# The next pass's h made in w_out from token-major row sums, with the seam's loads and banks rearranged

**Profile.** The page is one execution under the profiler, slowest core; times in us unless marked ns, Lnnn a source line. Parts: engine busy times, 40 slices in busy tenths (PEclk is TensorE's granted clock), DMA queues, the critical chain, the costliest instruction groups (busy, mean ns, idle before and its releaser), DMA issues.

```text
span 3363.9 us, 51049 instructions; the slowest of 8 cores (3324.7 to 3363.9 us)
## 1 busy us (share of the span) xinstructions
PE 3114.4 (93%) x17228; PEld 1485.3 (44%) x17228; DVE 1944.8 (58%) x4035; ACT 890.6 (26%) x1984; POOL 201.6 (6%) x332
## 2 busy tenths in 40 slices
PE   2567999999999999988999899999999999999996
PEld 1454444444444444433444445454444444444442
DVE  7666766556354636546448376557453735537368
ACT  2445255540141021131112135551141011010121
POOL 1510000000000000000000000000000000000000
PEclk9878999999999999989999899999999999999998
DMA  9983667889765564564455942426524444444444
GB/s 193 215 224 94 108 107 117 143 152 176 120 101 91 94 134 106 109 149 93 88 117 93 242 94 51 76 48 143 105 44 77 87 77 86 79 79 85 83 77 125
DMA packets 63675, 377.04 MB, mean 112 GB/s; under 512 B 6592, under 2 KB 14784, under 8 KB 27712
## 3 DMA queue, kind: packets, MB, share of 16 engines
q0 software_dynamic: 37584, 267.67, 46.5%
q1 hardware_dynamic: 25840, 106.11, 10.1%
HBM read 613.09 MB, written 28.31 MB: 191 GB/s over the span
## 4 chain that ended last, share of the span: by engine, by line
PE 78%; DMA 8%; DVE 7%; issue 3%; ACT 3%; DVEq 0%; SPq 0%; ACTq 0%; POOL 0%; POOLq 0%
PE pb L993 26%; PE pb L944 22%; PE pb L881 12%; DMA sqm<-x 4%; PE pb L612 4%; PE pb L925 3%; PE pb L929 2%; DMA WA<-WA_d 1%; PE pb L840 1%; PE pb L892 1%; DMA xst<-xp 1%; PE pb L903 1%; PE pb L842 1%; DMA out<-xr 1%; PE pb L647 1%
## 5 line engine op out<-in xcount | busy, mean ns | idle before, releaser
L993 PE MATMUL pb<-hh,ring 128*128 128x512 bf16 x4096 | 899.8, 382 | 8.5 <-ACT hh L1313 6.4
L993 PEld LDWEIGHTS pb<-hh,ring 128*128 128x128 bf16 x4096 | 402.6, 99 | 502.2 <-issue 36.5
L1394 DVE TENSOR_TENSOR A<-rl 128x512 bf16<-128x512 f32 x256 | 177.2, 692 | 512.8 <-ACT rl L1334 512.3
L881 PE MATMUL pb<-h,ring 128*128 128x512 bf16 x2048 | 463.1, 379 | 0.0
L1402 DVE SCALAR_TENSOR_TENSOR xr<-pb,mod,xr 128x512 f32<-128x512 f32 x320 | 239.7, 749 | 192.7 <-PE pb L993 129.3
L1334 ACT ACTIVATE rl<-pb 128x512 f32<-128x512 f32 x256 | 152.2, 594 | 634.9 <-PE pb L993 634.7
L881 PEld LDWEIGHTS pb<-h,ring 128*128 128x128 bf16 x2048 | 199.0, 98 | 239.6
L944 PE MATMUL pb<-sum,ring 128*128 128x512 bf16 x1024 | 234.1, 380 | 10.2 <-DVE sum L1394 7.7
L944 PE MATMUL pb<-A,ring 128*128 128x512 bf16 x1024 | 234.6, 383 | 3.6 <-ACT rl L1376 3.5
L944 PE MATMUL pb<-A,wsum 128*128 128x512 bf16 x1024 | 232.1, 380 | 0.4 <-DVE xr L1402 0.4
L993 PE MATMUL pb<-mg,ring 128*128 128x512 bf16 x1024 | 226.1, 383 | 0.0
(11 more groups left out here) (306 smaller groups left out, 3488.9 us busy)
## 6 DMA issues: line engine op xcount, KB each, us to landing
ring<-w POOLq DMA_DIRECT2D x128, 1024.0 KB, 8.2
ring_a<-w_ada POOLq DMA_DIRECT2D x48, 1024.0 KB, 11.5
xst<-xp SPq DMA_DIRECT2D x8, 2048.0 KB, 17.1
ring<-w_ga POOLq DMA_DIRECT2D x16, 1024.0 KB, 9.1
ring<-w_gs POOLq DMA_DIRECT2D x16, 1024.0 KB, 10.0
xr<-x SPq DMA_DIRECT2D x8, 2048.0 KB, 17.5
ring<-w_o POOLq DMA_DIRECT2D x16, 1024.0 KB, 12.7
sqm<-x SPq DMA_DIRECT2D x64, 256.0 KB, 5.1
```

Of the source, the lines that this page charges most:

```text
L881: mm = t.matmul(pb[s_ % 2][:], lhsT=ring[i][:, kc, mc * 128:(mc + 1) * 128], rhs=h[p][:, kc, hf * 512:(hf + 1) * 512], start=kc == 0, stop ...
L993: mm = t.matmul(pb[b][:], lhsT=ring[i][:, kc, mc * 128:(mc + 1) * 128], rhs=src[:, kc, cols], start=kc == 0, stop=kc == 15)
L1394: return v.tensor_tensor(out=out, in0=in0, in1=in1, op=op)
```

**Old kernel.**

| | value |
|---|---|
| profiled execution | 3365.5 us, span 3363.9 us |
| spans of cores 0 to 3 | 3324.7 to 3338.2 us, clock 0.975 to 0.977 |
| spans of cores 4 to 7 | 3338.1 to 3363.9 us, clock 0.968 to 0.973 |
| TensorE (PE) busy | 3114.4 us, 93% |
| VectorE (DVE) busy | 1944.8 us, 58% |
| ScalarE (ACT) busy | 890.6 us, 26% |
| bytes moved by this core's DMA | 377.04 MB, mean 112 GB/s |

**Reference program.**

```python
def _rmsnorm(x, g):
    y = x * rsqrt(mean(x * x, axis=-1) + EPS)
    return y * g

sh1, sc1, g1, sh2, sc2, g2 = split(silu(c) @ w_ada + b_ada, 6)
h = _rmsnorm(x, norm1_g) * (1 + sc1) + sh1
q, k, v, u, gate_a, gate_s = split(h @ w_in + b_in)
y_attn = sliding_window_attention(q, k, v, sinks, bias) @ w_attn_proj
z = gelu(s5_ssm(u))                       # complex diagonal scan + D u
y_ssm = (z * sigmoid(z @ w_glu + b_glu)) @ w_ssm_proj
merged = sigmoid(gate_a) * y_attn + sigmoid(gate_s) * y_ssm
x = x + g1 * (merged @ w_out)
h2 = _rmsnorm(x, norm2_g) * (1 + sc2) + sh2
x = x + g2 * (square(relu(h2 @ w_ff1)) @ w_ff2)
out = _rmsnorm(x, final_g)
```

**Patch.** The input gets a second copy of the second pass's x, `xt`, with 128 tokens on the partitions and 2048 features along a row. ScalarE squares and sums each of its eight tiles in one instruction, into a column of `ssx`, between the row of section 3 and w_out's squares. The four spreads of x, its scaling and its h are moved into w_out, in 16 pieces of 512 KB with three buffers in place of two; the buffers lie in the space that h2 takes from ig 27 on. The first and second loading in gq 1 and gq 2 are gone, as are the sums of x on TensorE. At the seam the two halves of the first pass's output have a diagonal each (`dgm`, `dgn`) and are both spread behind the third group of u, in banks 7 and 6; the output is stored in quarters, and WA is loaded ahead of the last two quarters of hf 1.

```diff
-X_STEP = {}
-for _k in range(32):
-    X_STEP.setdefault(min(8 * (_k // 8) + 2 + _k % 8, 31), []).append(_k)
+X_AT = {6 * n + 3 + s: (n, s) for n in range(4) for s in range(4)}
...
-    stg = [buf("stg%d" % i, T0 + 16384 + 5 * 2048 + 1024 * i, [128, 2, 256], BF16) for i in range(2)]
     dgm = lin("dgm", [128, 4, 128], F32)
-    rsm = lin("rsm", [128, 256], F32)
+    dgn = buf("dgn", T0 + 16384, [128, 4, 128], F32)
+    xtb = [buf("xtb%d" % i, T0 + 8192 * i, [128, 2048], F32) for i in range(2)]
+    xq = [buf("xq%d" % i, RC + 4096 * i, [128, 4, 256], F32) for i in range(3)]
+    stg = [buf("stg%d" % i, RC + 12288 + 2048 * i, [128, 4, 256], BF16) for i in range(2)]
+    rsx = [buf("rsx%d" % i, RC + 16384 + 1024 * i, [128, 256], F32) for i in range(2)]
...
-                e.wait_ge(stored[1].sem, stored[1].at(0))
-                load(flat(WA[1], 5), WA_d, wa_in, 1)
-                e.wait_ge(stored[2].sem, stored[2].at(0))
+                e.wait_ge(stored[2].sem, stored[2].at((0, 3)))
                 load(flat(rot, 4), ROT_d, rot_in, 1)
-                e.wait_ge(stored[3].sem, stored[3].at(0))
+                e.wait_ge(stored[3].sem, stored[3].at((0, 3)))
...
+            def tokens(lo, hi):
+                for i in range(lo, hi):
+                    if i < 2:
+                        e.wait_ge(d_gl.sem, d_gl.at((0, 0, 0, 0)))
+                    else:
+                        e.wait_ge(a_sq.sem, a_sq.at(("xt", i - 2)))
+                    load(xtb[i % 2][:], dram["xt"][i], xt_in[i % 2], i)
+
+            if p == 0:
+                tokens(0, 4)
             e.wait_ge(d_mg.sem, d_mg.at((p, 7, 1)))
             load(x1[p][1][:, 0], dram["x"][4 * p + 2], res_in[1], (p, 0))
+            if p == 0:
+                tokens(4, 8)
             e.wait_ge(d_mg.sem, d_mg.at((p, 15, 1)))
             load(x1[p][1][:, 1], dram["x"][4 * p + 3], res_in[1], (p, 1))
             if p == 0:
-                def piece(k, what):
-                    n, s_ = divmod(k, 8)
-                    load(sqm[k % 2][:].rearrange("p (k n) -> p k n", k=2), dram["x"][4 + n][:, 2 * s_:2 * s_ + 2, :], x_in[k % 2], (what, k))
+                def piece(k):
+                    n, s_ = divmod(k, 4)
+                    if k < 3:
+                        e.wait_ge(mm_m.sem, mm_m.at((0, 15, 1, 1)))
+                    else:
+                        e.wait_ge(a_h.sem, a_h.at(("x", k - 3)))
+                    load(xq[k % 3][:], dram["x"][4 + n][:, 4 * s_:4 * s_ + 4, :], xq_in[k % 3], k)
 
                 def keep(k):
-                    n, s_ = divmod(k, 8)
+                    n, s_ = divmod(k, 4)
                     e.wait_ge(a_h.sem, a_h.at(("x", k)))
-                    e.dma_start(out=H_d[:, 2 * s_:2 * s_ + 2, n * 256:(n + 1) * 256], in_=stg[k % 2][:]).then_inc(
+                    e.dma_start(out=H_d[:, 4 * s_:4 * s_ + 4, n * 256:(n + 1) * 256], in_=stg[k % 2][:]).then_inc(
                         h_stored[k % 2].sem, h_stored[k % 2].up(k, 16))
 
-                for k in range(32):
-                    if k < 2:
-                        e.wait_ge(d_add.sem, d_add.at(("wo", 0, 31)))
-                    elif (k - 2) % 8 == 0:
-                        e.wait_ge(a_sq.sem, a_sq.at(("x", (k - 2) // 8, 0)))
-                    else:
-                        e.wait_ge(d_add.sem, d_add.at((("x", (k - 2) // 8), (k - 2) % 8)))
-                    piece(k, "s")
-                for k in range(32):
-                    if k < 2:
-                        e.wait_ge(d_add.sem, d_add.at((("x", 3), 6 + k)))
-                    else:
-                        e.wait_ge(a_h.sem, a_h.at(("x", k - 2)))
-                    piece(k, "a")
-                    if k:
-                        keep(k - 1)
-                keep(31)
+                for k in range(18):
+                    if k < 16:
+                        piece(k)
+                    if k >= 2:
+                        keep(k - 2)
                 e.wait_ge(mm_f1.sem, mm_f1.at((0, 3, 31)))
                 for i in range(2):
-                    e.wait_ge(h_stored[i].sem, h_stored[i].at(30 + i))
+                    e.wait_ge(h_stored[i].sem, h_stored[i].at(14 + i))
                 load(h[1][:], H_d, h_in, 0)
             for hf in range(2):
-                if p == 0:
-                    e.wait_ge(d_out.sem, d_out.at((p, hf, 15)))
+                for k4 in range(4):
+                    if p == 0 and (hf, k4) == (1, 2):
+                        e.wait_ge(stored[1].sem, stored[1].at((0, 3)))
+                        load(flat(WA[1], 5), WA_d, wa_in, 1)
+                    e.wait_ge(d_out.sem, d_out.at((p, hf, 4 * k4 + 3)))
                     for n in range(2):
-                        e.dma_start(out=out_d[4 * p + 2 * hf + n], in_=x1[p][hf][:, n]).then_inc(
-                            stored[2 * hf + n].sem, stored[2 * hf + n].up(p, 16))
-                else:
-                    for k4 in range(4):
-                        e.wait_ge(d_out.sem, d_out.at((p, hf, 4 * k4 + 3)))
-                        for n in range(2):
-                            e.dma_start(out=out_d[4 * p + 2 * hf + n][:, 4 * k4:4 * k4 + 4, :],
-                                        in_=x1[p][hf][:, n, 4 * k4:4 * k4 + 4, :]).then_inc(
-                                stored[2 * hf + n].sem, stored[2 * hf + n].up((p, k4), 16))
...
                             sums(("f", 0, 1), summ[1], 4, ("f2", 0, 31))
-                        if (m, hf) == (0, 1):
+                        if (m, hf) == (1, 0):
                             spread(("f", 0, 0), dgm, 4, (d_out, (0, 0, 15)))
-                        if (m, hf) == (1, 0):
-                            spread(("f", 0, 1), dgm, 4, (d_out, (0, 1, 15)), 6)
+                            spread(("f", 0, 1), dgn, 4, (d_out, (0, 1, 15)), 6)
...
+                if p == 0 and ig in (1, 7, 13, 19):
+                    spread(("x", ig // 6), dgm, 2, (a_rsb, ("x", ig // 6)), 6)
...
-                    if p == 0 and gq == 1 and ig in (9, 17, 25):
-                        sums(("x", ig // 8 - 1), summ[(ig // 8 - 1) % 2], 2)
-                    if p == 0 and gq == 2:
-                        if ig == 1:
-                            sums(("x", 3), summ[1], 2)
-                        if ig % 8 == 1:
-                            spread(("x", ig // 8), dgm, 2, (a_rsb, ("x", ig // 8)))
...
                 row(3, 7)
+                for i in range(8):
+                    a.wait_ge(xt_in[i % 2].sem, xt_in[i % 2].at(i))
+                    a.activation(out=xtb[i % 2][:], in_=xtb[i % 2][:], func=AF.Square, accum_out=ssx[:, i:i + 1]).then_inc(
+                        a_sq.sem, a_sq.up(("xt", i)))
+                a.wait_ge(a_sq.sem, a_sq.at(("xt", 7)))
+                a.activation(out=ssx[:], in_=ssx[:], func=AF.Sqrt, bias=eps_t[:], scale=1.0 / D).then_inc(a_rt.sem, a_rt.up("xt"))
...
                 square_x1(("wo", p, ig), ig, hf, m, m == 0)
+                if p == 0 and ig in (2, 8, 14, 20):
+                    n = ig // 6
+                    if n >= 2:
+                        a.wait_ge(d_xr.sem, d_xr.at(("x", 4 * n - 5)))
+                    rstd(("x", n), 2, rsx[n % 2][:], 6)
+                if p == 0 and ig in X_AT:
+                    n, s_ = X_AT[ig]
+                    k = 4 * n + s_
+                    a.wait_ge(d_xr.sem, d_xr.at(("x", k)))
+                    if k >= 2:
+                        a.wait_ge(h_stored[k % 2].sem, h_stored[k % 2].at(k - 2))
+                    for c in range(4):
+                        kc = 4 * s_ + c
+                        ins = a.activation(out=stg[k % 2][:, c, :], in_=xq[k % 3][:, c, :], func=AF.Identity, bias=mo(0)[:, kc:kc + 1],
+                                           scale=gm1[:, kc:kc + 1])
+                    ins.then_inc(a_h.sem, a_h.up(("x", k)))
+                if p == 0 and ig == 26:
+                    for i in range(2):
+                        a.wait_ge(h_stored[i].sem, h_stored[i].at(14 + i))
...
-                    if p == 0 and gq == 1:
-                        n, s_ = divmod(ig, 8)
-                        a.wait_ge(x_in[ig % 2].sem, x_in[ig % 2].at(("s", ig)))
-                        if s_ == 0 and n >= 2:
-                            a.wait_ge(mm_sum.sem, mm_sum.at(("x", n - 2)))
-                        a.activation(out=(sqm[ig % 2] if s_ else summ[n % 2])[:], in_=sqm[ig % 2][:], func=AF.Square).then_inc(
-                            a_sq.sem, a_sq.up(("x", n, s_)))
-                        if ig in (10, 18, 26):
-                            root(("x", ig // 8 - 1), 2, rt[(ig // 8 - 1) % 2])
-                    if p == 0 and gq == 2:
-                        if ig == 2:
-                            root(("x", 3), 2, rt[1])
-                        if ig % 8 == 2:
-                            if ig > 2:
-                                a.wait_ge(d_xr.sem, d_xr.at(("x", ig - 3)))
-                            rstd(("x", ig // 8), 2, rsm[:])
-                        for k in X_STEP.get(ig, ()):
```

(116 more changed lines are left out.)

**Forecast.** TensorE was taken to bound the kernel. About 58 us saved (MLP 40, seam 18) stood against about 58 us added in w_out, a sum near zero: likeliest 3358 us, range 3325 to 3396 us.

**Effect.** New time over old: 1.0091, so slower.

The changed kernel takes 3393.13 us (median of 16 runs). The kernel before took 3362.85 us in the runs beside it (median of 15), so the change makes it 0.91% slower: ratio 1.0091, interval 1.0067 to 1.0115. The medians are over all runs, the ratio over those in which no four cores showed a lower clock than the other four; the fourth experiment has no such run, and is read from cores 0 to 3, which kept their clock.

What follows compares the result with a forecast made beforehand.

Steps and rivals of the forecast that it cites:

- What the MLP gives back: First pass's MLP: taking squares, sums and h pieces out removes idle time and low clock, 46 us less, 40 counted.
- The stall for the squares: w_out's first spread: TensorE stands until VectorE has all eight sums, some 45 us, and 5 us of low clock behind.
- Pieces, stores and weights in the rest of w_out: Rest of w_out: 12 MB of pieces and stores cost some 8 us more through late weights.
- The seam: Seam between passes: the earlier WA load removes its 14 us wait and some 4 us of clock, 18 us.
- The way to slower that the prediction named: All of w_out: pieces, stores and weights fill the DMA, 70 us more, 3430 us; slower by over 2% had chance 0.08.

Runs made afterwards that it cites:

- the fourth experiment: Changed kernel with the squares ahead of the row of section 3 and no pieces in w_out; spans of 3321.7 to 3330.7 us on cores 0 to 3.

**Why the prediction was right in its verdict and missed two of its terms.**

The forecast was no change, 3358 us with a range of 3325 to 3396 us; 3393 us lies in the range, close to its end, and the change is 0.91% slower where a sum near zero was forecast. The range held because it was wide: two terms missed the same way, by 38 us together, and the other two gave 8 us back. The main cause: moving the next pass's row sums and h out of the MLP won 41 us there, and cost 75 us in w_out and the quarter of the MLP after it, since TensorE stood 42 us there for squares that ScalarE took up too late, and since the DMA in w_out, 80% busy before, got 21 MB more.

- **What the MLP gives back: 40 us forecast, right.** Taking the squares, sums and pieces out of the quarters gq 1 and gq 2 was to win this. gq 1 went from 213.8 to 208.9 us and gq 2 from 244.3 to 207.8 us, together 41.4 us. All of the idle time and low clock of these stretches came from the work for the next pass.
- **The stall for the squares: 45 us and 5 us of low clock forecast, 43 us measured together, right.** ScalarE was to square the eight tiles only behind a row that it copies at the end of the merge, with six of them still to be loaded. It copied that row at 825.7 us, had two of eight tiles, and finished the eighth at 872.6 us; TensorE waited 42.1 us for the first spread. With the pieces left out and this stall in place, w_out took 161.2 us, 43 us more than the 117.8 us before. The granted clock was 0.51 in the 40 us in which TensorE did nothing, and 0.81 in the 20 us behind them. The order on ScalarE is shown to be its cause: with the squares put ahead of the row, w_out fell by 28 us and the time to 3366.7 us. That is not all 43 us, as the tiles then load during the merge, where the DMA is full too (a share of 1.01): the merge grew by 8 us, and with the pieces left out as well w_out still took 133 us.
- **Pieces, stores and weights in the rest of w_out: 8 us forecast, 31 us measured. This is the step that failed most.** The forecast gave the 8 us no working, and named late weights as the way. In the changed kernel TensorE waits 6.5 us for weights behind the stall, but 11.5 us for a later spread, whose diagonal VectorE makes in order behind pieces that it waits for; with the squares put first the two waits are 11.7 and 24.5 us. With the pieces left out w_out fell by 26 us and gq 0 by 5.4 us, with the squares late; with the squares first it was 26 us again. The DMA had 95 us of work (time of all 16 engines) in the 119 us of w_out before, and 147 us in 162 us with the squares put first. The forecast knew the DMA's share of 1.00 in a window of this stage, beside 200 GB/s, and used it for the tiles, but not to price the pieces. In that stage 1 MB of weights takes 0.741 x 119 / 13.86 = 6.4 us of all 16 engines, and 1 MB of the plain loads and stores 0.319 x 162 / 15.44 = 3.3 us. The 12.6 MB of pieces and stores are then some 42 us of DMA work, an estimate, where 24 us were free. With the stores alone left out and the squares first, w_out fell by 14 us and TensorE's long waits there were for weights. The way to slower that the prediction named, a DMA full for all of w_out, happened in part, at less than half of its 70 us: the share was 0.94 to 1.03 from 895 to 955 us, and 0.36 from 975 to 995 us.
- **The seam: 18 us forecast, at most 3 us measured. This step failed as well.** The earlier load of WA was to remove TensorE's whole wait for it. The forecast took the load's new place in the program for an earlier start. With the seam put back alone, the stages around it grew by 2.7 us, which is within the scatter of the cores, and the kernel did not get slower (3385.8 against 3387.1 us). WA's load waits for the last quarter of the store ahead of it, 25.1 us, and takes 25.9 us itself, in a stretch in which the DMA's share is about 1.00 with or without the change; the mean wait for WA over the cores went from 16.7 to 14.1 us, and was 16.5 and 18.5 us in two other kernels with the new seam.

With the measured terms the sum closes: -41 - 3 + 43 + 31 = 30 us, and the medians are 30 us apart. The four terms are differences of the same stage times, so their sum checks the stages and not the causes.

The Trainium skill, in "DMA: Bandwidth & Descriptors", section "Queues, rings and completion order", says that each DMA engine takes turns between the queues it has work for, a packet at a time. The trace is in line with this but does not show the turns themselves: stores of 256 KB into H_d landed in 2.2 us at best and in 30.0 us at worst, in stretches where weights and pieces were in flight, and more staging buffers moved that wait to the loads without shortening the stage (156.4 against 158.9 us).

**What to carry to other kernels.**

Before work is moved from a stage with idle time into one with a full TensorE, read the DMA's share of the target stage, not its GB/s, and price the moved bytes by the DMA time per MB of their own kind. Where an engine runs its instructions in order, look at what stands ahead of the new ones: one copy that waited for the end of the merge turned 89 us of idle ScalarE into a 42 us stall of TensorE, and a small diagonal behind a late piece on VectorE made TensorE wait another 11.5 us. A transfer put earlier in the program starts no earlier when the event that it waits for lands at the same time.

**What the runs showed of the hardware that was not expected.**

Nearly the same DMA share goes with rates that differ by a factor of two: in w_out before the change 135 GB/s went with a share of 0.80, and 274 GB/s with 0.92 in the stall, where plain loads made up most of the bytes. The weights are float32 in HBM and bf16 in the ring, so the core's trace counts 377 MB moved, while HBM read 613 MB. Per MB read from HBM the weights' 6.4 us are 3.2 us, close to the 3.3 us of the plain loads and stores. The price also depends on the load: in the second pass's MLP, at a share of 0.42 and 78 GB/s, 1 MB moved takes 5.4 us. The Trainium skill, in "DMA: Bandwidth & Descriptors", section "SWDGE vs HWDGE vs iDMA", says that a cast during a DMA is for GpSimd's queue alone; all the dear megabytes here are of that queue, but no run here parts the cost of the cast and its larger reads from the queue's.
